# Hybrid state-space layer on one core: parameter queue, gate order, early products of the prompt, norm and masks at the change of group

## Chip, cores and metric

One Trainium2 chip, one core. The metric is the device time of one execution in microseconds (us): the median of the runs. A profile is one execution taken by the hardware profiler, with its own time.

## What is computed

One layer of a streaming encoder in fp32 on 640 token columns: 512 of a prompt (four tiles of 128) and 8 x 16 sampled ones (a fifth tile of 128). Width 1024. Cut to what matters:

```
x = x + 0.5 * swiglu(rmsnorm(x), ffn1)                       # FFN width 2816
u = rmsnorm(x); P = u @ w_in                                 # lru_x, lru_gate, z, xBC, dt, gate logits
A: y_lru = gelu(lru_gate) * RG_LRU(conv4(lru_x))             # then @ w_br_lru
B: x_s, B, C = silu(conv4(xBC))                              # 4 groups of 8 heads, state 128
   y = SSD_scan(x_s, dt, A, B, C, state) + D * x_s
   y = rmsnorm_per_group(y * silu(z))                        # then @ w_br_ssd
x = x + (sigmoid(gA) * branch_A + sigmoid(gB) * branch_B) @ w_out
x = x + 0.5 * swiglu(rmsnorm(x), ffn2);  out = rmsnorm(x)
```

The new states of both branches and the last rows of both convolutions are outputs as well.

## The kernel before

**Units.** All weights are streamed. A product in fp32 is taken as three products of cut operands, `w_hi·a_hi`, `w_lo·a_hi`, `w_hi·a_lo` (`products`, L648, on TensorE). One unit is 128 output channels by 640 columns: 8 weight tiles, three products, two halves of 320 columns, 48 matmuls. SyncE's queue (SP) loads the raw weights of a unit into one of two sides of `w_raw` (L341) when `w_lo` of the unit two before is made; ACT makes `w_hi` (L970), DVE makes `w_lo` (L1299). There are two output buffers `pu` in PSUM, so an output can begin only when the one two before has been consumed.

**Start.** SP issues the tokens (`x_rows`, L359), the first unit's weights in four pieces (L361), the second unit's (L341), then 19 small parameter transfers (L372 to L381), the last two of which, `d_skip`, read one number per head into 64 x 16 places each; then the loop over the FFN's units. TensorE waits for the parameters in `first_rows`, before it transposes the history of the convolutions (L714). POOL makes its masks first, and then waits until FFN 1 is done.

**Groups of branch B.** The order in a group g is a table, `FILL` (L47 to L63), which all engines follow. Four convolution units `xb(g,0..3)`; then `before`: the gate unit `z(g,0)` and the branch unit `br(g-1,0)` (two outputs, half a unit each, with the `y` of the group before); then for each prompt tile t `scores`, the units `beside[t]`, `inner`, the units `behind[t]`; then the sampled tile, the unit `sampled_unit`, and the states: `old_states` are transposed on TensorE (L892) into `pu`, copied by DVE to `h_t` (L1724), used (L902), and the new ones built (L914) and added by DVE to `h_a` or `h_b` (L1741). Units `gs(m)` are gate logits of the merge; ACT and DVE turn them into `gbuf` (L1575), one buffer, which goes out to memory before the next gate may write it.

A convolution unit is evicted by ACT (L1067 to L1070), DVE adds three taps (`xf<-ext,vec,xf`, L1293), ACT takes a tanh (L1189), DVE finishes the SiLU (`xf<-rtmp,xf`). A `z` unit is gated by ACT and DVE (`sz<-sz,pu`, L1293), which frees its output.

**Norm.** After the states of a group DVE multiplies `xf` by `sz` over all 640 columns (L1766), ACT squares, DVE adds the squares (L1314). In the next group, behind the second convolution (`k == 1`), TensorE sums over channels (L663), ACT takes `ln` and `exp` with a table load ahead of each (L986 to L992), DVE refines `rstd` (L1326 to L1329). `rstd` is then used on the outputs of `br` (L1599).

**POOL.** In a group it loads decays `es` (L533) and old states (L539), copies history for the convolutions (L491, L497), and for each tile builds the masked operands `m_hi` and `m_lo` (L580) that `scores` needs.

Of the kernel before, what the change touches and what calls it, by code (L numbers as in the profile page):

```python
# [102 lines left out]
TAIL_OUTS = 5  # L103
XB_AT = {name: n for n, name in enumerate(name for name in U_AT if name[0] == "xb")}
# [7 lines left out]
SQG = PAIRS  # L112
# [49 lines left out]
def layer(nc, x_prompt, x_sample, state_lru_conv, state_lru_h, state_ssd_conv, state_ssd_h,  # L162
# [7 lines left out]
    with ctx:  # L170
# [160 lines left out]
        def _(sp):  # L331
# [32 lines left out]
            rows = [(ssd_conv_w[0].rearrange("w (k p) -> (w k) p", p=P), 0, 0),  # L364
                    (ssd_conv_b[0].rearrange("(k p) -> k p", p=P), 0, V_SCB),
                    (lru_conv_b[0].rearrange("(k p) -> k p", p=P), 0, V_LCB),
                    (lru_conv_w[0].rearrange("w (k p) -> (w k) p", p=P), 1, V_LCW - 128)]
            for w, c in ((lru_b_rg, V_BR), (lru_b_ig, V_BI), (lru_lambda, V_LAM), (norm_ffn1_g, V_NF1),
                         (norm_mix_g, V_NMIX), (norm_ffn2_g, V_NF2), (ssd_norm_g, V_SNG), (b_gate, V_BG)):
                rows.append((w[0].rearrange("(k p) -> k p", p=P), 1, c - 128))  # L370
            for src, t, r in rows:
                sp.dma_start(vec_rows[r:r + src.shape[0], t, :], src).then_inc(s["params"], 16)  # L372
            sp.dma_start(hist_rows[:, 0:D_MODEL], state_lru_conv[0].rearrange("b w c -> (b w) c")).then_inc(s["params"], 16)
            sp.dma_start(hist_rows[:, D_MODEL:], state_ssd_conv[0].rearrange("b w c -> (b w) c")).then_inc(s["params"], 16)
            sp.dma_start(h0_rows[:, :], state_lru_h[0]).then_inc(s["params"], 16)
            for c, w in enumerate((ssd_dt_bias, ssd_A_log)):
                sp.dma_start(head_row[:, c, :], w.to_broadcast([P, HEADS])).then_inc(s["params"], 16)
            with nc.allow_non_contiguous_dma(reason="one number per head"):
                by_pair = ssd_D[0].rearrange("(q two) -> two q", two=2)
                for two in range(2):  # L380
                    sp.dma_start(d_skip[two * HD:(two + 1) * HD, :],  # L381
                                  by_pair[two:two + 1].to_broadcast([HD, GROUPS * PAIRS])).then_inc(s["params"], 16)
            assert len(rows) + 7 == N_PARAMS
# [64 lines left out]
        def _(pool):  # L448
# [29 lines left out]


# [47 lines left out]
            pool.wait_ge(s["htail_in"], 1 + 2 * KT)  # L527
            for g in range(GROUPS):
# [36 lines left out]
                if g:  # L565
                    pool.wait_ge(s["hs_out1"], g * 32)
                for t in range(NT):
# [7 lines left out]
                    le = le_mask[:, t // (NT - 1), :].unsqueeze(1).to_broadcast([P, HPG, P])  # L575
                    for part, dst in ((da_hr, m_hi), (da_lo, m_lo)):
                        col = part[:, t, g * HPG:(g + 1) * HPG]
                        if part is da_hr:
                            col = col.bitcast(F32)
                        pool.tensor_tensor(dst[:, :, :], col.unsqueeze(2).to_broadcast([P, HPG, P]), le,  # L580
                                           ALU.mult).then_inc(s["m_built"], 1)
# [4 lines left out]
                pool.wait_ge(s["ssd_p"], g * SP_GRP + SP * (NT - 1) + SP_SEG)  # L586
                load_state(1)
# [1287 lines left out]
```

## Time and profile before

| what | us |
|---|---|
| median of 3 runs | 2025.96 (2025.59 to 2028.82) |
| the profiled execution, its own time | 2023.61 |
| its span in the trace | 2022.0 |
| PE (TensorE matmul) busy | 1917.1, 95% of the span |
| DVE (VectorE) busy | 1148.7, 57% |
| ACT (ScalarE) busy | 627.3, 31% |
| POOL (GpSimd) busy | 181.0, 9% |

The mean granted clock of TensorE was 0.969 of full speed. Busy shares are means over all stages. In a row of the timeline, the bracket at the end says how long the engine idled before, and on what; idle time of an engine that does not set the end costs nothing.

### The profile page before, as it was taken

The page shows a single profiled execution, that of the slowest core. Times are in us where ns is not written, and L with a number is a line of the kernel's source. Part 1 is how long each engine was busy: PE and PEld are TensorE (multiplying, and loading weights), DVE is VectorE, ACT ScalarE, POOL GpSimd, SP SyncE. Part 2 cuts the span into 40 slices and gives each one's busy share as a digit, 9 for nine tenths or more (in the row PEclk, how much of TensorE's full clock was granted, in tenths as well). Part 3 has the DMA queues.
Part 4 walks back from the last instruction along what each step waited for, and adds up shares of the span by engine and source line. Part 5 has one row for each costly group of instructions (what it writes and reads, how often), then busy time and mean ns, then how long its engine had stood idle before and what let it go on. Part 6 is the DMA issues. An engine that isn't in the chain of part 4 may idle for free.

```text
span 2022.0 us, 31509 instructions
## 1 busy us (share of the span) xinstructions
PE 1917.1 (95%) x12827; PEld 1858.5 (92%) x12827; DVE 1148.7 (57%) x1343; ACT 627.3 (31%) x819; POOL 181.0 (9%) x241
## 2 busy tenths in 40 slices
PE   5999999999799999998999999899899999999997
PEld 5999999999699999988988897888799999999996
DVE  5443443345587766547768887787655433442444
ACT  4221332223477632214224222411333221221222
POOL 0000000000012121101221320220000000000000
PEclk8999999999899999999999998999899999999998
DMA  4222222222222323333233223223532222222222
GB/s 120 73 79 63 73 73 83 73 67 78 99 71 72 100 75 86 107 103 90 58 107 100 68 76 111 81 76 112 193 94 81 80 76 73 73 73 75 81 60 75
DMA packets 270395, 172.16 MB, mean 85 GB/s; under 512 B 8686, under 2 KB 261862, under 8 KB 270009
## 3 DMA queue, kind: packets, MB, share of 16 engines
q1 hardware_dynamic: 242668, 130.11, 22.5%
q0 software_dynamic: 6576, 26.26, 4.1%
q10 hardware_dynamic: 21072, 14.69, 2.3%
q8 instruction: 57, 0.93, 0.2%
q14 instruction: 22, 0.18, 0.0%
HBM read 150.54 MB, written 20.48 MB: 85 GB/s over the span
## 4 chain that ended last, share of the span: by engine, by line
PE 77%; DVE 11%; ACT 5%; issue 4%; DMA 3%; DVEq 0%; ACTq 0%; POOL 0%; SPq 0%; POOLq 0%
PE pu L648 69%; DVE xf L1293 2%; ACT w_hi L970 1%; DMA merged<-gate_spill 1%; PE pn L843 1%; DMA w_raw<-in_ffn_w_up_dram 1%; PE pn L853 1%; PE pn L902 1%; DVE w_lo L1299 1%; PE pn L871 1%; PE pu L892 1%; PE pn L875 1%; DMA gate_spill<-gbuf 1%; DVE squares L1293 1%; DVE xc L1293 0%
## 5 line engine op out<-in xcount | busy, mean ns | idle before, releaser
L1299 DVE TENSOR_TENSOR w_lo<-w_raw,w_hi 128x1024 fp32r<-128x1024 f32 x240 | 295.7, 1232 | 573.3 <-ACT w_hi L970 571.2
L648 PE MATMUL pu<-act_hi,w_hi 128*128 128x320 f32 x2336 | 543.6, 314 | 35.3 <-DVE ff_g L1355 12.7
L648 PE MATMUL pu<-act_lo,w_hi 128*128 128x320 f32 x2336 | 536.3, 311 | 2.3 <-DVE act_lo L1338 2.2
L648 PE MATMUL pu<-act_hi,w_lo 128*128 128x320 f32 x2336 | 535.8, 311 | 0.0
L970 ACT ACTIVATE w_hi<-w_raw 128x1024 fp32r<-128x1024 f32 x240 | 253.7, 1057 | 735.3 <-PE pu L648 691.3
L648 PEld LDWEIGHTS pu<-act_hi,w_hi 128*128 128x128 f32 x2336 | 395.5, 190 | 51.4 <-issue 23.5
L648 PEld LDWEIGHTS pu<-act_lo,w_hi 128*128 128x128 f32 x2336 | 393.6, 189 | 3.9 <-DVE act_lo L1338 3.5
L648 PEld LDWEIGHTS pu<-act_hi,w_lo 128*128 128x128 f32 x2336 | 394.4, 189 | 0.0
L648 PE MATMUL pu<-h_hi,w_hi 128*128 128x320 f32 x1056 | 241.6, 310 | 0.6 <-DVE ff_g L1355 0.6
L648 PE MATMUL pu<-h_lo,w_hi 128*128 128x320 f32 x1056 | 241.2, 310 | 0.0
L648 PE MATMUL pu<-h_hi,w_lo 128*128 128x320 f32 x1056 | 241.2, 310 | 0.0
L648 PEld LDWEIGHTS pu<-h_hi,w_hi 128*128 128x128 f32 x1056 | 177.1, 188 | 1.1 <-DVE ff_g L1355 0.9
L648 PEld LDWEIGHTS pu<-h_lo,w_hi 128*128 128x128 f32 x1056 | 177.1, 188 | 0.3 <-DVE h_lo L1364 0.3
L648 PEld LDWEIGHTS pu<-h_hi,w_lo 128*128 128x128 f32 x1056 | 177.0, 188 | 0.0
L1672 DVE TENSOR_TENSOR lmat<-lmat,cbm 128x1024 f32<-128x1024 f32 x20 | 90.0, 4502 | 2.7 <-ACT lmat L1214 0.4
L648 PE MATMUL pu<-yn_hi,w_hi 128*128 128x320 f32 x256 | 66.4, 343 | 19.7 <-DVE sz L1293 9.9
L648 PEld LDWEIGHTS pu<-yn_hi,w_hi 128*128 128x128 f32 x256 | 46.5, 203 | 25.6 <-DVE sz L1293 10.7
L648 PE MATMUL pu<-yn_lo,w_hi 128*128 128x320 f32 x256 | 61.7, 324 | 0.0
L648 PE MATMUL pu<-yn_hi,w_lo 128*128 128x320 f32 x256 | 61.6, 324 | 0.0
L1005 ACT ACTIVATE ff_t<-ff_g 128x640 f32<-128x640 f32 x44 | 32.5, 739 | 90.8 <-DVE ff_g L1355 90.8
L1293 DVE SCALAR_TENSOR_TENSOR xf<-ext,vec,xf 128x640 f32<-128x640 f32 x48 | 54.6, 1137 | 5.7 <-ACT xf L1070 4.2
L1293 DVE SCALAR_TENSOR_TENSOR ff_a<-ff_t,ff_g 128x640 f32<-128x640 f32 x44 | 36.3, 825 | 35.4 <-ACT ff_t L1005 35.4
(292 smaller groups left out, 1954.2 us busy)
## 6 DMA issues: line engine op xcount, KB each, us to landing
w_raw<-in_ffn_w_up_dram SPq DMA_DIRECT2D x87, 512.0 KB, 3.8
w_raw<-in_w_in_dram SPq DMA_DIRECT2D x73, 512.0 KB, 3.9
w_raw<-in_ffn_w_down_dram SPq DMA_DIRECT2D x32, 512.0 KB, 3.9
w_raw<-in_w_br_ssd_dram SPq DMA_DIRECT2D x16, 512.0 KB, 3.5
w_raw<-in_ffn_w_down_dram SPq DMA_DIRECT2D x16, 384.0 KB, 3.4
es<-e_spill POOLq DMA_DIRECT2D x40, 128.0 KB, 3.0
merged<-gate_spill POOLq DMA_DIRECT2D x8, 640.0 KB, 4.9
h_a<-in_state_ssd_h_dram POOLq DMA_DIRECT2D x8, 512.0 KB, 6.1
```

The costliest lines, as they stand in the source:

```text
L648: ins = pe.matmul(dst[:, h, :], w[:, side, c, :], a[:, k, h * HALF:(h + 1) * HALF], start=(at == 0), stop=(at == n - 1))
L843: ins = pe.matmul(pn[1][:, b, :], gt_r[:, t // (NT - 1), :], m[:, 4 * b:4 * b + 4, :].rearrange("p h l -> p (h l)"), start=(part == 0), st ...
L853: ins = pe.matmul(pn[0][r:r + HD, 0, (h // 2) * P:(h // 2 + 1) * P], xd[:, h, :], lmat[:, h, :], start=True, stop=True)
L871: ins = pe.matmul(pn[0][:, 1, q * P:(q + 1) * P], ht[:, 2 * q:2 * q + 2, :].rearrange("n a b -> n (a b)"), xft(g, 5)[:, t * P:(t + 1) * P] ...
L875: pe.matmul(pn[1][:, 1, :], b_tok[:, :], xdd[:, :, :].rearrange("p h d -> p (h d)"), start=True, stop=True).then_inc(s["ssd_p"], 1)
L892: ins = pe.transpose(pu[o % 2][:, b // 4, (b % 4) * P:(b % 4 + 1) * P], h0[qq][:, a, b, :], ident[:, :])
L902: ins = pe.matmul(pn[0][:, 1, q * P + b * DEC_L:q * P + (b + 1) * DEC_L], h0_t[:, a, b, :], xft(g, 5)[:, c:c + DEC_L], start=True, stop=True)
L970: act.activation(w_hi[:, side, :, :], w_raw[:, side, :, :], ACT.Copy).then_inc(s["w_hi_done"], 1)
L1005: act.activation(ff_t[:, :], ff_g[:, :], ACT.Tanh, scale=0.5).then_inc(s["ff_th"], 1)
L1293: return dve.scalar_tensor_tensor(out=dst, in0=a, scalar=scalar, in1=b, op0=op0, op1=op1)
L1299: dve.tensor_tensor(w_lo[:, side, :, :], w_raw[:, side, :, :], w_hi[:, side, :, :].bitcast(F32), ALU.subtract).then_inc(s["w_lo_done"], 1)
L1672: done(dve.tensor_tensor(lmat[:, :, :], lmat[:, :, :], cbm[:, :].unsqueeze(1).to_broadcast([P, HPG, P]), ALU.mult))
```

## The change

1. The 19 parameter transfers go out on POOL's queue, after its masks, no longer on SP's.
2. In groups 1 and 2 the gate that stood behind tile 3 stands behind tile 0; three branch units lie between the two gates.
3. The prompt's 512 columns of `xf * sz`, and the sum of their squares, are done beside the old states, after their first decay; the 128 sampled columns follow at the group's end in one pass, one square and four small adds. The second pair of new states is added ahead of the passes `xf<-xf,d_skip,es` of the sampled tile.
4. The norm of the group before stands behind the fourth convolution (`NORM_AT = 3`) on TensorE, ACT and DVE.
5. POOL builds the first tile's `m_hi`, `m_lo` at the end of the group before, and loads the second half of the old states before the tiles. `m_hi`, `m_lo` share memory with `h_t` now, and not with `h_b`; DVE waits for the last use of the masks before it copies old states.

```diff
-               [[("br", g - 1, 1)], [("br", g - 1, 2)], [("br", g - 1, 3)], [("gs", 2 * g - 2)]],
+               [[("gs", 2 * g - 2)], [("br", g - 1, 1)], [("br", g - 1, 2)], [("br", g - 1, 3)]],
...
+NORM_AT = PAIRS - 1
...
-SQG = PAIRS
+SQG = PAIRS + 1
...
-                sp.dma_start(vec_rows[r:r + src.shape[0], t, :], src).then_inc(s["params"], 16)
+                pool.dma_start(vec_rows[r:r + src.shape[0], t, :], src).then_inc(s["params"], 16)
...
+            def build_m(g, t):
+
+                if t or g:
+                    pool.wait_ge(s["ssd_p"], g * SP_GRP + SP * (t - 1) + SP_SEG if t else g * SP_GRP)
+                le = le_mask[:, t // (NT - 1), :].unsqueeze(1).to_broadcast([P, HPG, P])
+                for part, dst in ((da_hr, m_hi), (da_lo, m_lo)):
...
+            build_m(0, 0)
             for g in range(GROUPS):
...
+                load_state(1)
                 for t in range(NT):
...
-                pool.wait_ge(s["ssd_p"], g * SP_GRP + SP * (NT - 1) + SP_SEG)
-                load_state(1)
...
                     xbc_front(g + 1, 5)
                     xbc_last(g + 1, 5)
+                    build_m(g + 1, 0)
...
-                    if g and k == 1:
+                    if g and k == NORM_AT:
                         norm_sum(SQ_GRP + g * SQG)
...
-                    act.wait_ge(s["yz"], (g - 1) * SQG + q + 1)
+                    act.wait_ge(s["yz"], (g - 1) * SQG + SQG)
...
-                fill(sampled_unit + middle)
+                fill(sampled_unit)
+                for q in range(PAIRS):
+                    act.wait_ge(s["yz"], g * SQG + q + 1)
+                    square_tile(SQ_GRP + g * SQG + q, q % 2, xf[:, q, 0:SEQ])
+                fill(middle)
...
                 fill(sampled_unit)
+                sp_(NT - 1, SP_SEG)
                 old_states(0)
                 decay_in(NT - 1)
                 decay_states(0)
+                sv(NT - 2, SV_Y)
+                for q in range(PAIRS):
+                    dve.tensor_tensor(xf[:, q, 0:SEQ], xf[:, q, 0:SEQ], sz[:, q, 0:SEQ], ALU.mult).then_inc(s["yz"], 1)
+                clear_sum(g + 1)
+                for q in range(PAIRS):
+                    add_square(SQ_GRP + g * SQG + q, q % 2, SEQ)
...
-                outputs(NT - 1)
-                new_states(1)
+                outputs(NT - 1, lambda: new_states(1))
+                sv(NT - 1, SV_Y_LAST)
+                ys = xf[:, 0:PAIRS, SEQ:TOK]
+                dve.tensor_tensor(ys, ys, sz[:, :, SEQ:TOK], ALU.mult).then_inc(s["yz"], 1)
+                dve.wait_ge(s["sq_done"], SQ_GRP + g * SQG + SQG)
+                sampled_sum = rvar[:, SEQ:TOK]
+                for q in range(PAIRS):
+                    ins = dve.tensor_tensor(sampled_sum, sampled_sum, squares[:, 0, q * P:(q + 1) * P], ALU.add)
```

What the change moves, in the engines' own order. SP's queue at the start of the program, before (L359 and L361 are tokens and first weights, `vec_rows` to `d_skip` the parameters):

```order
L361 DMA w_raw<-in_ffn_w_up_dram 128x2x128 x4
L341 DMA w_raw<-in_ffn_w_up_dram 128x8x128
L372 DMA vec_rows<-in_ssd_conv_w_dram 96x128
L372 DMA vec_rows<-in_ssd_conv_b_dram 24x128
...
L377 DMA head_row<-in_ssd_dt_bias_dram 128x32
L377 DMA head_row<-in_ssd_A_log_dram 128x32
L381 DMA d_skip<-in_ssd_D_dram 64x16x1 x2
```

And after; the row that follows the branch into the loop is the third unit's weights:

```order
L361 DMA w_raw<-in_ffn_w_up_dram 128x2x128 x4
L341 DMA w_raw<-in_ffn_w_up_dram 128x8x128
L349 UNCONDITIONAL_BRANCH
L349 ISA
L341 ISA
L341 DMA w_raw<-in_ffn_w_up_dram 128x8x128
```

The parameters no longer stand ahead of the loop's loads on SP; the same 19 issues stand on POOL between its masks and the spill of `x`.

DVE in group 1, from the first old states to the end of the group, before (`bc` is the convolution unit of the next group that runs there):

```order
L1724 COPY h_t<-pu 128x1024 x2
L1731 TENSOR_TENSOR h_a<-h_a,es 128x1024 x2
L1299 TENSOR_TENSOR w_lo<-w_raw,w_hi 128x1024
L1293 SCALAR_TENSOR_TENSOR bc<-ext,vec,bc 128x640 x3
L1724 COPY h_t<-pu 128x1024 x2
...
L1680 TENSOR_TENSOR es<-es,pn 128x512
L1682 TENSOR_TENSOR es<-es,pn 128x512
L1293 SCALAR_TENSOR_TENSOR xf<-xf,d_skip,es 128x128 x4
L1741 TENSOR_TENSOR h_b<-h_b,pu 128x1024 x2
L1309 MEMSET rvar 128x640
L1766 TENSOR_TENSOR xf<-xf,sz 128x640 x2
```

And after:

```order
L1738 COPY h_t<-pu 128x1024 x2
L1745 TENSOR_TENSOR h_a<-h_a,es 128x1024 x2
L1766 TENSOR_TENSOR xf<-xf,sz 128x512 x4
L1321 MEMSET rvar 128x640
L1326 TENSOR_TENSOR rvar<-rvar,squares 128x512 x4
L1311 TENSOR_TENSOR w_lo<-w_raw,w_hi 128x1024
...
L1694 TENSOR_TENSOR es<-es,pn 128x512
L1755 TENSOR_TENSOR h_b<-h_b,pu 128x1024 x2
L1305 SCALAR_TENSOR_TENSOR xf<-xf,d_skip,es 128x128 x4
L1783 TENSOR_TENSOR xf<-xf,sz 128x4x128
L1787 TENSOR_TENSOR rvar<-rvar,squares 128x128 x4
```

Nine passes over the prompt's columns moved in front of the next weights' `w_lo`, and `h_b` moved ahead of the `xf` passes.

DVE behind the third convolution of group 2, before (`L1326` to `rstd` is the norm of group 1, already ahead of the third one's taps):

```order
L1326 TENSOR_SCALAR rvar<-pn 128x640
L1328 TENSOR_TENSOR squares<-rvar,rstd 128x640
L1329 TENSOR_TENSOR squares<-squares,rstd 128x640
L1293 SCALAR_TENSOR_TENSOR rstd<-squares,rstd 128x640
L1299 TENSOR_TENSOR w_lo<-w_raw,w_hi 128x1024
L1293 SCALAR_TENSOR_TENSOR xf<-ext,vec,xf 128x640 x3
L1293 SCALAR_TENSOR_TENSOR xf<-rtmp,xf 128x640
L1299 TENSOR_TENSOR w_lo<-w_raw,w_hi 128x1024
L1293 SCALAR_TENSOR_TENSOR xf<-ext,vec,xf 128x640 x3
L1293 SCALAR_TENSOR_TENSOR xf<-rtmp,xf 128x640
L1299 TENSOR_TENSOR w_lo<-w_raw,w_hi 128x1024
L1293 SCALAR_TENSOR_TENSOR sz<-sz,pu 128x640
```

And after, from the fourth convolution's taps:

```order
L1305 SCALAR_TENSOR_TENSOR xf<-ext,vec,xf 128x640 x3
L1305 SCALAR_TENSOR_TENSOR xf<-rtmp,xf 128x640
L1338 TENSOR_SCALAR rvar<-pn 128x640
L1340 TENSOR_TENSOR squares<-rvar,rstd 128x640
L1341 TENSOR_TENSOR squares<-squares,rstd 128x640
L1305 SCALAR_TENSOR_TENSOR rstd<-squares,rstd 128x640
L1311 TENSOR_TENSOR w_lo<-w_raw,w_hi 128x1024
L1305 SCALAR_TENSOR_TENSOR sz<-sz,pu 128x640
```

The norm moved past two convolutions and stands now between the fourth one and the gate `sz` of `z(2,0)`.

## Rows read from the trace of the kernel before

**Rows 1.** The page's first part: busy us, share of the span, instructions.
```profile
PE 1917.1 (95%) x12827; PEld 1858.5 (92%) x12827; DVE 1148.7 (57%) x1343; ACT 627.3 (31%) x819; POOL 181.0 (9%) x241
```

**Rows 2.** Waits of PE: waiting line, what released it: us in total, times, longest.
```profile
PE pu L892 <- DVE gbuf L1575: 10.1, 3, 4.3
PE pu L648 <- DVE sz L1293: 9.9, 3, 3.8
PE pu L648 <- DVE xf L1293: 8.9, 4, 3.5
...
PE pu L648 <- DVE h_b L1741: 4.8, 4, 2.0
```

**Rows 3.** Timelines (start, length, engine, line, operation) of SP, DVE, PE near the start.
```profile
16.63 1.44 SPq L381 DMA_DIRECT2D d_skip<-in_ssd_D_dram  x2
21.14 23.41 SPq L341 DMA_DIRECT2D w_raw<-in_ffn_w_up_dram  x3
...
29.85 0.82 DVE L1293 SCALAR_TENSOR_TENSOR rstd<-rtmp,rstd 128x640 f32<-128x640 f32 x1
42.78 1.22 DVE L1299 TENSOR_TENSOR w_lo<-w_raw,w_hi 128x1024 fp32r<-128x1024 f32 x1 [12.11 <-ACT w_hi L970]
...
44.79 0.90 PE L648 MATMUL pu<-act_hi,w_hi 128*128 128x320 f32 x2 [12.66 <-DVE ff_g L1355]
...
145.66 1.54 PE L714 MATMUL pn<-ident,hist_rows 24*128 24x24 f32 x22
```

**Rows 4.** DMA from 20 to 36 us: queue and issues; last, the page's issues.
```profile
q1 hardware_dynamic: 1673, 0.01, 4.6%
...
w_raw<-in_ffn_w_up_dram SPq DMA_DIRECT2D x2, 512.0 KB, 20.0
...
w_raw<-in_ffn_w_up_dram SPq DMA_DIRECT2D x87, 512.0 KB, 3.8
```

**Rows 5.** PE by windows: us, busy (count), granted clock, DMA share, GB/s.
```profile
44.80:52.00 7.20, 7.20 (x35) 0.67 0.51 146
943.00:949.00 6.00, 6.00 (x31) 0.72 0.37 93
...
1052.60:1060.00 7.40, 7.36 (x49) 0.77 0.17 61
1112.60:1119.00 6.40, 6.35 (x43) 1.00 0.34 96
```

**Rows 6.** Timeline of PE at the old states of groups 1 and 3.
```profile
1052.64 0.56 PE L892 MATMUL pu<-ident,h_a 128*128 128x128 f32 x3 [4.32 <-DVE gbuf L1575]
...
1388.35 0.88 PE L892 MATMUL pu<-ident,h_a 128*128 128x128 f32 x6 [1.94 <-DVE gbuf L1575]
```

**Rows 7.** Timelines of ACT and DVE: convolutions of group 0, then of group 2.
```profile
708.70 1.06 ACT L970 ACTIVATE w_hi<-w_raw 128x1024 fp32r<-128x1024 f32 x1 [0.79 <-PE pu L648]
...
714.21 0.74 ACT L1189 ACTIVATE rtmp<-xf 128x640 f32<-128x640 f32 x1 [2.86 <-DVE xf L1293]
...
1103.42 1.28 ACT L986 ACT_TABLE_LOAD   x1
...
1109.62 0.83 DVE L1293 SCALAR_TENSOR_TENSOR rstd<-squares,rstd 128x640 f32<-128x640 f32 x1
...
1117.74 5.76 DVE L1293 SCALAR_TENSOR_TENSOR xf<-ext,vec,xf 128x640 f32<-128x640 f32 x3 [0.42 <-ACT xf L1070]
```

**Rows 8.** Timeline of DVE at the old states of group 1, then of group 3.
```profile
1064.68 1.22 DVE L1299 TENSOR_TENSOR w_lo<-w_raw,w_hi 128x1024 fp32r<-128x1024 f32 x1 [6.88 <-ACT w_hi L970]
...
1395.62 1.23 DVE L1724 COPY h_t<-pu 128x1024 f32<-128x1024 f32 x1 [2.66 <-PE pu L892]
...
1404.23 0.69 DVE L1682 TENSOR_TENSOR es<-es,pn 128x512 f32<-128x512 f32 x1
1404.95 1.14 DVE L1293 SCALAR_TENSOR_TENSOR xf<-xf,d_skip,es 128x128 f32<-128x128 f32 x4
```

**Rows 9.** Groups of POOL by line: busy us, mean ns; idle before, by releaser.
```profile
L580 POOL TENSOR_TENSOR m_hi<-da_hr,le_mask 128x1024 fp32r<-128x1024 f32 x20 | 40.1, 2007 | 0.5
```

More of the change, by code:

```diff
@@ L363, in _ @@
             load(1, 0, 2, 0, cols(ffn1_w_up[0], FFN))
[L364 to L371, printed above, removed]
-                sp.dma_start(vec_rows[r:r + src.shape[0], t, :], src).then_inc(s["params"], 16)
[L373 to L383, printed above, removed]
             load_ffn(*FFNS[0], True)
@@ L477, in _ @@
             assert steps[0] == N_CONST, steps
+            rows = [(ssd_conv_w[0].rearrange("w (k p) -> (w k) p", p=P), 0, 0),
+                    (ssd_conv_b[0].rearrange("(k p) -> k p", p=P), 0, V_SCB),
+                    (lru_conv_b[0].rearrange("(k p) -> k p", p=P), 0, V_LCB),
+                    (lru_conv_w[0].rearrange("w (k p) -> (w k) p", p=P), 1, V_LCW - 128)]
+            for w, c in ((lru_b_rg, V_BR), (lru_b_ig, V_BI), (lru_lambda, V_LAM), (norm_ffn1_g, V_NF1),
+                         (norm_mix_g, V_NMIX), (norm_ffn2_g, V_NF2), (ssd_norm_g, V_SNG), (b_gate, V_BG)):
+                rows.append((w[0].rearrange("(k p) -> k p", p=P), 1, c - 128))
+            for src, t, r in rows:
+                pool.dma_start(vec_rows[r:r + src.shape[0], t, :], src).then_inc(s["params"], 16)
+            pool.dma_start(hist_rows[:, 0:D_MODEL], state_lru_conv[0].rearrange("b w c -> (b w) c")).then_inc(s["params"], 16)
+            pool.dma_start(hist_rows[:, D_MODEL:], state_ssd_conv[0].rearrange("b w c -> (b w) c")).then_inc(s["params"], 16)
+            pool.dma_start(h0_rows[:, :], state_lru_h[0]).then_inc(s["params"], 16)
+            for c, w in enumerate((ssd_dt_bias, ssd_A_log)):
+                pool.dma_start(head_row[:, c, :], w.to_broadcast([P, HEADS])).then_inc(s["params"], 16)
+            with nc.allow_non_contiguous_dma(reason="one number per head"):
+                by_pair = ssd_D[0].rearrange("(q two) -> two q", two=2)
+                for two in range(2):
+                    pool.dma_start(d_skip[two * HD:(two + 1) * HD, :],
+                                  by_pair[two:two + 1].to_broadcast([HD, GROUPS * PAIRS])).then_inc(s["params"], 16)
+            assert len(rows) + 7 == N_PARAMS
             pool.wait_ge(s["out_free"], O_DT)
@@ L574, in _ @@
                         load_decay(t)
[L575 to L581, printed above, removed]
+                        build_m(g, t)
                 if g in (1, 2):
@@ L1233, in _ @@
                         act.dma_start(h_dst[g * PAIRS + 2 * qq + a], h0[qq][:, a, :, :]).then_inc(s[f"hs_out{qq}"], 16)
+                act.wait_ge(s["yz"], g * SQG + SQG)
+                square_tile(SQ_GRP + g * SQG + PAIRS, 0, xf[:, 0:PAIRS, SEQ:TOK],
+                            squares[:, 0, 0:PAIRS * P].rearrange("p (q c) -> p q c", q=PAIRS))
                 fill(after)
-                for q in range(PAIRS):
-                    act.wait_ge(s["yz"], g * SQG + q + 1)
-                    square_tile(SQ_GRP + g * SQG + q, q % 2, xf[:, q, :])
                 if g < GROUPS - 1:
@@ L1689, in outputs @@
                         done(dve.tensor_tensor(hv, hv, pn[1][:, 1, :], ALU.add))
+                    if between:
+                        between()
                     for q in range(PAIRS):
```

32 lines of the change are left out of this document (17 added, 15 removed).

## The prediction

> **What bounds the kernel now.** I began with the busy shares [rows 1]: TensorE's matmuls fill 95% of the span, VectorE (DVE) 57%, ScalarE (ACT) 31%, GpSimd (POOL) 9%. The diff takes no product away, so only time in which TensorE idles, or runs at the lower clock after it idled, can be won. Next came TensorE's waits, summed by what released it [rows 2]: three of these sums are places that the diff touches. The 10.1 us on `gbuf` are the waits of the transposes of the old states for the group's second gate; the 9.9 us on `sz` and 8.9 us on `xf` are the waits around the convolution units at each change of group; 4.8 us on `h_b` end the groups. The largest single wait, 12.66 us, lies at the start [rows 3]. Third, the granted clock after such waits: the stretch behind the first runs at 0.67 of full speed, the one behind the longest wait on `xf` (3.5 us) at 0.72, the one behind a 4.32 us wait at 0.77, while the stretch behind a shorter wait on `xf` (the other three are 8.9 − 3.5 = 5.4 us together) has 1.00 [rows 5]. The clock falls from 2.4 to 1.2 GHz for part of such a stretch; a wait of about 4 us costs more than itself.
>
> **The start.** In [rows 3] SP issues the last two parameter transfers (`d_skip`, one number per head) at 16.63 us, and the weights of the third unit at 21.14 us. Between 20 and 36 us the chip moves next to nothing: 1673 packets of 0.01 MB, with the engines 4.6% busy, while the 512 KB load that usually takes 3.8 us takes 20.0 [rows 4]. The weights stand behind the tiny packets in one queue. ACT can cut them only then, DVE makes `w_lo` at 42.78, the FFN's gate product (`ff_g`) follows in its queue, and TensorE, whose output buffer that product frees, goes on at 44.79.
> With the parameters on POOL's queue the load issued at 21.14 should land near 25. Then the norm of the first unit comes last: DVE ends `rstd` at 29.85 + 0.82 = 30.67; from the start of `w_lo` to TensorE's start it is 44.79 − 42.78 = 2.01, so TensorE starts at 32.7 to 32.8 instead of 44.79. **12.0 us.** The idle time left is 12.66 − 12.0 = 0.7 us, which by [rows 5] costs no clock: of the 7.2 us at 0.67, 7.2 × 0.33 = **2.4** come back. Sum 14.4. The parameters are first needed by TensorE's transposes of the history, now at 145.66 [rows 3], after the change at 131. What POOL pays is 19 issues; the trace shows none of these on POOL, the two `d_skip` on SP took 1.44 us together [rows 3], so some 0.72 × 19 = 14 us by the dearest of them, in which POOL has nothing else to do. The load of the third unit is issued no earlier (it waits for `w_lo` of the first), so the shorter list on SP itself is worth nothing.
> The Trainium skill, "DMA: Bandwidth & Descriptors", section "Issuing engines are not separate DMA queues", speaks against this part: transfers started by several engines interleave on the same 16 engines, and only the issue time is saved. By it the term would be 0 instead of 14.4. The 4.6% of [rows 4] are on the other side: the load waited while the engines stood idle, so what it lacked was its place in the queue.
>
> **The gates.** In groups 1 and 2 two gates follow each other; the second uses the buffer that the first is still writing out, and the transposes wait 4.32 us in group 1 [rows 6]. In group 3 a branch unit stands between them already, and 1.94 us remain [rows 6]. Group 2's wait is what is left of the sum: 10.1 − 4.32 − 1.94 = 3.84. With three units between, I take 1.94 for both: 2.38 + 1.90 = 4.3 us. It could be nothing at all that remains (8.2), if it is still the spill. The clock behind: 7.4 us at 0.77 gives 1.7 for each of the two = 3.4. Together **7.7**. Which branch unit runs beside which tile has one answer: nothing, the same units run, all ready long before.
>
> **The change of group.** Here TensorE waits 9.9 + 8.9 = 18.8 us in three boundaries [rows 2]. Now the norm stands after the second convolution, in the middle of the chain convolution, SiLU; at the fourth one, DVE's three taps take 5.76 us [rows 7], where ACT waits only 2.86 us for them in group 0; POOL is building masked tiles then, and it builds one in 2.0 us [rows 9].
> After the change the norm stands behind the fourth convolution, and POOL's build comes earlier. I count from S, TensorE's start on the unit after that convolution. In group 0 that is 708.70 − 0.79 = 707.91, and the tanh of the convolution ends at 714.21 + 0.74 = 714.95, S + 7.04 [rows 7]. The norm lasts from ACT's table load at 1103.42 to the end of `rstd` at 1109.62 + 0.83 = 1110.45, 7.03 us [rows 7]. Then DVE has `w_lo` (1.22 [rows 3]) and `sz` (a pass over 128x640, 0.82) before the output of z comes free: S + 16.1. TensorE has meanwhile the norm's sum (four matmuls, I take 0.7), z and half of the branch unit. A unit is 48 matmuls; 43 take 6.35 us [rows 5], so 7.1 and 3.5: it reaches S + 11.4 and waits 4.7 us for `sz`. So the waits don't go; seven of them become three, 14.1 us instead of 18.8: **4.7**. One wait of over 3.5 us fewer (the first boundary has one on `xf` as well, 6.0 us at 0.72) gives 1.7: sum **6.4**.
> The bounds: if POOL's collision is all that there is and the norm hides, all 18.8 go and about 5 of clock with them (+17); if the norm's chain is stretched by 1.5 us each (an ACT cut in between costs 1.04 and DVE's next `w_lo` 1.22), the term falls to 2.
>
> **Old states and tail.** DVE gets nine passes over 512 columns, each at most the 0.69 us of `es` [rows 8], 6.2 us, beside the old states. In group 1 DVE idles there for 6.88 us, which covers it; in group 3 only 2.66 us are free [rows 8], so the next copy of the old states comes 3.6 us late, and TensorE's wait on `h_b` grows. On the other side the second new states now come ahead of the four `xf` passes of 1.14 us together [rows 8]. Group 3: +3.6 − 1.1 = +2.5; in the others I allow half a us of delay, so −0.6, −0.6, and −0.3 where less was waited: **1.0 lost**. The rest of the tail (one pass and four small adds for the sampled columns, the squares on ACT) lies beside the next group's first convolutions, or in group 3 beside the gate unit; cost 0, and if that cover is gone at most about 3 us in one place, since before it was nine full passes there.
>
> **Sum.** 14.4 + 7.7 + 6.4 − 1.0 = 27.5. The profiled execution took 2023.61 us, span 2022.0; it lies 2.35 below the median of 2025.96. 2023.6 − 27.5 = 1996.1; from the median 1998.5. I give **1997**.
>
> **Rivals.**
> *The weights stay late* (10%). Tiny packets are written slowly whichever queue holds them: if an engine can't take a weight packet while a four-byte one is under way, the third unit lands at about 41 as before. For it: 16 us for 0.01 MB; against it: 4.6% busy. The start gives 0 to 1: 1997 + 14 = 2011. This is the result that the skill's rule would give.
> *POOL's early build holds DVE's tail* (9%). It is released by the last use of the old states, just when DVE does `es`, `h_b` and the passes on `xf`; at the fourth convolution such a meeting stretched DVE's taps from 2.86 to 5.76. Price: two builds of 2.0 us, so 3.8 of DVE in groups 1 and 2, and 1.7 of clock behind each longer wait: 11 us, 2008. Against it: before new states come only passes with one operand in PSUM. In group 0 a further unit covers it.
> The Trainium skill, "SBUF — State Buffer", section "Who interferes with whom", says that a DVE instruction with two SBUF inputs contends with a GpSimd instruction that reads SBUF, and one with at most one doesn't; by that this rival costs nothing before the new states. The taps of [rows 7] agree with the first half; no row here shows the second.
> *Slower: the parameters come too late* (3%). POOL's queue takes the 2048 four-byte packets one by one. Before, 1673 of them went in 16 us, 9.6 ns each. They must be in at 131; the gain is gone if the last comes 27.5 us later, at 158, that is 140 us after its start at 18, or 68 ns each: 7 times slower. At ten times it is 18 + 197 = 215, 84 late, less 27.5 won: 2080.
> *The gates keep their waits* (5%), if the 4.32 is not the buffer but the gate's own chain: 7.7 less, 2005.
>
> **How the numbers follow.** Forecast 73%, the rivals 10, 9, 3 and 5. In the forecast the unknowns are the boundary (2 to 17), the gate's rest (±4) and the old states (−2 to +3): 1987 to 2004. The range must take in two of the rivals: **1987 to 2011**. About 0.2% (4 us) is what a measurement of this kernel can tell from no change; from 2026 that is 2022 to 2030, and nothing but the slower rival, or three misses at once, comes there. Faster 0.95, same 0.02, slower 0.03.
>
> **What will show it.** At the start: the third load lands in under 6 us, TensorE's wait under 1 us near 32, clock 1.00 behind it. Gates: waits on `gbuf` near 2 us in groups 1 to 3. Boundaries: no wait on `xf`, one of 4 to 5 us on `sz` each, no taps of 5.76. Group 3: `h_b` over 4 us. It is wrong if the third load takes more than 10 us, if TensorE waits for the parameters at its transposes of the history, if waits on `sz` exceed 6 us, or if new waits on `h_b` or `xf` of over 3 us stand in groups 1 and 2.

## The result: 12 us faster, where 29 were forecast

The changed kernel takes 2014.23 us in the median of four runs (2005.02 to 2015.61); the kernel before, run beside it, 2026.48 (2025.59 to 2028.82). The ratio is 0.993, with a 95% interval of 0.9903 to 0.9956. The forecast was 1997 in a range of 1987 to 2011, so the time lies just outside, on the slow side, next to the price of the first rival (2011).

The profiled execution of the changed kernel is its fastest run: 2005.02 us at a mean granted clock of 0.974, while its other runs had 0.965 to 0.968 and took 2013 to 2016 (the kernel before has 0.969 in its profile, and 0.962 to 0.968 in its runs beside the experiments below). Set against the 2023.61 of before, this one profile would show 18.6 us; 6.7 of them are TensorE's busy time, 1910.4 where it was 1917.1 for the same instructions, which is the clock of that run. I read its waits from it; of the clock I speak by an experiment that differs in part 1 only and whose profile was taken at 0.969 (`e3_params_on_sp`, below).

The page of the changed kernel, first part, as [rows 1]:

```profile
PE 1910.4 (95%) x12827; PEld 1851.3 (92%) x12827; DVE 1143.8 (57%) x1363; ACT 629.0 (31%) x823; POOL 193.9 (10%) x260
```

The waits of TensorE, as [rows 2]: waiting line, what released it, us in total, times, longest.

```profile
PE pu L656 <- DVE ff_g L1367: 14.0, 2, 13.4
PE pu L656 <- DVE sz L1305: 11.2, 3, 3.7
...
PE pu L900 <- DVE gbuf L1587: 5.8, 3, 1.9
...
PE pu L922 <- DVE h_t L1738: 3.7, 3, 2.9
```

TensorE's idle time is 2003.4 − 1910.4 = 93.0 us, against 2022.0 − 1917.1 = 104.9. The waits on `gbuf` fell from 10.1 to 5.8, those of the changes of group from 9.9 + 8.9 to 11.2, the waits on `h_b` gave place to smaller ones on `h_t`. But the wait at the start is still there, a little longer. The timeline there (start, length, engine, line, operation, idle time before and its releaser), to set beside [rows 3]:

```profile
41.72 1.06 ACT L978 ACTIVATE w_hi<-w_raw 128x1024 fp32r<-128x1024 f32 x1 [14.30 <-DMA w_raw<-in_ffn_w_up_dram]
...
44.92 0.90 PE L656 MATMUL pu<-act_hi,w_hi 128*128 128x320 f32 x2 [13.39 <-DVE ff_g L1367]
```

The DMA view, to set beside [rows 4]: an issue from 14 to 20 us; then, from 20 to 36 us, the queues (packets, MB, share of the 16 engines' time; `q0` is POOL's, `q1` SP's) and an issue. In a row of issues, KB each and the median of the us to landing stand last:

```profile
d_skip<-in_ssd_D_dram POOLq DMA_DIRECT2D x2, 4.0 KB, 18.2
...
q0 software_dynamic: 37, 0.00, 65.6%
q1 hardware_dynamic: 211, 0.11, 2.2%
...
w_raw<-in_ffn_w_up_dram SPq DMA_DIRECT2D x2, 512.0 KB, 19.7
```

The two loads of `d_skip`, 4 KB each, take 18.2 us on POOL's queue, and the weights, with nothing slow ahead of them in SP's queue now, land 19.7 us after their issue, as before (20.0). The same pieces that were 1673 packets and 4.6% of the time on SP's queue are 37 packets and 65.6% on POOL's: neither figure can be compared between the two queues.

### The profile page after: what moved, and what is told of

It reads as the page before. It is cut to its first block, busy times and chain, and to the rows that moved or that the text cites. A ratio compares the mean times of both kernels' runs of the same rounds, so it can differ in the third digit from the quotient of the medians.

```text
span 2003.4 us, 31545 instructions
## 1 busy us (share of the span) xinstructions
PE 1910.4 (95%) x12827; PEld 1851.3 (92%) x12827; DVE 1143.8 (57%) x1363; ACT 629.0 (31%) x823; POOL 193.9 (10%) x260
## 4 chain that ended last, share of the span: by engine, by line
PE 82%; DVE 9%; ACT 4%; issue 3%; DMA 2%; POOL 0%; DVEq 0%; ACTq 0%; SPq 0%; POOLq 0%
PE pu L656 74%; PE pn L851 1%; DMA w_raw<-in_ffn_w_up_dram 1%; PE pu L922 1%; PE pn L910 1%; ACT w_hi L978 1%; PE pn L861 1%; DMA merged<-gate_spill 1%; PE pn L879 1%; DVE w_lo L1311 1%; PE pn L883 1%; DVE squares L1305 1%; DVE xc L1305 0%; DVE bc L1305 0%; PE pn L753 0%
## 5 line engine op out<-in xcount | busy, mean ns | idle before, releaser
L1311 DVE TENSOR_TENSOR w_lo<-w_raw,w_hi 128x1024 fp32r<-128x1024 f32 x240 | 299.8, 1249 | 558.2 <-ACT w_hi L978 556.9
L656 PEld LDWEIGHTS pu<-act_hi,w_hi 128*128 128x128 f32 x2336 | 393.9, 189 | 39.6 <-issue 19.7
L656 PE MATMUL pu<-yn_hi,w_hi 128*128 128x320 f32 x256 | 66.1, 341 | 21.6 <-DVE sz L1305 11.2
L547 POOL DMA_DIRECT2D es<-e_spill x40 | 25.1, 632 | 249.4 <-PE pn L851 244.9
```

The source lines that it names most:

```text
L547: pool.dma_start(es[two * HD:(two + 1) * HD, t % 2, :, :], rows[two:two + 1].to_broadcast([HD, PAIRS, P])).then_inc(s[f"es_in{t % 2}"], 16)
L656: ins = pe.matmul(dst[:, h, :], w[:, side, c, :], a[:, k, h * HALF:(h + 1) * HALF], start=(at == 0), stop=(at == n - 1))
L1311: dve.tensor_tensor(w_lo[:, side, :, :], w_raw[:, side, :, :], w_hi[:, side, :, :].bitcast(F32), ALU.subtract).then_inc(s["w_lo_done"], 1)
```

## Experiments

Theory T at this point: `d_skip`, read one number at a time, is 2048 pieces of four bytes, and they hold the DMA engines themselves; the queue they stand in does not matter. All changes of time below are medians; each kernel ran beside the kernel before, and the ratio with its interval is to that.

### The start: `e1_dskip_rows`, `e2_before_dskip`, `e3_params_on_sp`, `e11_dskip_twice`

The edit of the first two reads whole rows; the second half of the partitions reads from one number further on, so that one column index serves both halves:

```diff
-        d_skip = sb(ctx, "d_skip", [P, GROUPS * PAIRS])
+        d_skip = sb(ctx, "d_skip", [P, HEADS])
...
-                    pool.dma_start(d_skip[two * HD:(two + 1) * HD, :],
-                                  by_pair[two:two + 1].to_broadcast([HD, GROUPS * PAIRS])).then_inc(s["params"], 16)
+            for two in range(2):
+                pool.dma_start(d_skip[two * HD:(two + 1) * HD, 0:HEADS - two],
+                            ssd_D[:, two:].to_broadcast([HD, HEADS - two])).then_inc(s["params"], 16)
...
-d_skip[:, g * PAIRS + q:g * PAIRS + q + 1]
+d_skip[:, 2 * (g * PAIRS + q):2 * (g * PAIRS + q) + 1]
```

> The changed kernel with one edit: the two d_skip loads read whole rows of 32 and 31 numbers per partition (128 pieces of about 128 bytes) instead of one number at a time (2048 pieces of 4 bytes); still on POOL's queue. Theory T (the four-byte pieces hold the DMA engines, whichever queue issues them): the third unit's weights land about 4 us after their issue at 21, TensorE's wait of 13.39 us near 45 us becomes about 0.7, and with the clock behind it some 14 us go: 2014 becomes about 2000. Rival U (the weights are late for a reason of their own, in SP's queue or in what it waits for): the wait stays at 13 us and the time at 2014.

Measured: 1998.91 us, ratio 0.9864 (0.9843 to 0.9885), 15.3 less than the changed kernel. Its timeline of TensorE at the start:

```profile
32.61 0.57 PE L654 MATMUL pu<-act_hi,w_hi 128*128 128x320 f32 x2 [0.65 <-DVE ff_g L1365]
```

Its issues from 20 to 36 us:

```profile
w_raw<-in_ffn_w_up_dram SPq DMA_DIRECT2D x3, 512.0 KB, 3.7
```

The weights land in 3.7 us, TensorE goes on at 32.61 after 0.65 us. This is, to a tenth, what the prediction had worked out for the start (32.7 to 32.8, 0.7 us of wait); only it is another edit that gives it. With it the time, 1998.91, comes within 2 us of the forecast of 1997; as the terms of the sum are off in both directions (below), that is luck.

The kernel before with that edit, its parameters still on SP's queue:

> The kernel before with the same edit of the two d_skip loads, which stay on SP's queue with the other parameters. Theory T: the wait of 12.66 us falls to about 1, as nothing slow stands ahead of the weights, and 2026 becomes about 2012, without any move to POOL's queue. Rival Q (a parameter list ahead of the weights in SP's queue costs by itself): the wait stays above 5 us.

Measured: 2010.02 us, ratio 0.9917 (0.9895 to 0.9939), 17 less than before. The wait is the same 0.65 us:

```profile
33.34 0.57 PE L646 MATMUL pu<-act_hi,w_hi 128*128 128x320 f32 x2 [0.65 <-DVE ff_g L1353]
```

So neither the list of 19 transfers nor SP's queue costs TensorE anything at this place; the form of two of them costs all of it.

The changed kernel with part 1 alone undone (`sp.dma_start` for `pool.dma_start` in the 19 issues, in their old place):

> The changed kernel with the 19 parameter loads back on SP's queue, one number at a time as before: part 1 alone is undone. Theory T: the wait near 45 us is 12.5 to 13.5 as in both kernels, and the time is that of the changed kernel, 2014 within 3. Rival (the queue move gained something that another place gave back): 2020 or more.

Measured: 2013.13 us, ratio 0.9921 (0.9892 to 0.995), the wait 13.12 us. Part 1 is worth nothing either way.

The last of this group doubles the suspected cost: a second tile gets the same two loads once more.

```diff
...
-                for two in range(2):
-                    pool.dma_start(d_skip[two * HD:(two + 1) * HD, :],
...
+                for dst in (d_skip, d_skip2):
+                    for two in range(2):
+                        pool.dma_start(dst[two * HD:(two + 1) * HD, :],
...
```

> The changed kernel with the two d_skip loads of one number at a time issued twice, the second pair into a tile that nobody reads: 4096 pieces instead of 2048. Theory T (the pieces hold the DMA engines at a fixed price each; the weights land when the last is through): the wait of 13.4 us near 45 us grows by the time of 2048 pieces, 16 to 19 us, to about 30, and 2014 becomes 2030 to 2034. Rival (only the first pieces matter, or the queues share the engines evenly): the wait grows by less than 5 us.

Measured: 2033.93 us, ratio 1.0043 (1.0025 to 1.0061). TensorE at the start:

```profile
64.79 0.90 PE L658 MATMUL pu<-act_hi,w_hi 128*128 128x320 f32 x2 [32.45 <-DVE ff_g L1369]
```

The issues from 20 to 36 us:

```profile
w_raw<-in_ffn_w_up_dram SPq DMA_DIRECT2D x2, 512.0 KB, 39.8
```

The wait grew by 32.45 − 13.39 = 19.06 us for 2048 more pieces, 9.3 ns each, near the 16 us for 1673 (9.6 ns) of [rows 4], though that was another queue. Weights that are issued later on another queue stand behind them all the same. What theory T forecast came in all four runs. That it is the DMA engines which the pieces hold, and not something else that all these transfers share, is argued: `e1_dskip_rows` changes the number and the size of the pieces at once, and no run parts the engines from the memory at either end.

### The change of group: `e5_norm_second`, `e7_masks_late`, `e6_norm_after_z`, `e12_dskip_norm_second`

The prediction gave the norm's new place and the early masks one common term. These runs part them. First the norm back behind the second convolution, masks still early:

```diff
-NORM_AT = PAIRS - 1
+NORM_AT = 1
```

> The changed kernel with one edit: the norm stands behind the second convolution again (NORM_AT 1), all else as changed, so POOL's masks are still early and the taps of the fourth convolution should take 2.7 us. My working for the boundary (the norm's place is what is worth 4.7 to 6.4 us): waits on xf of 2.3 to 3.5 come back, 7 to 9 us, and sz still waits some: 2014 becomes 2016 to 2021. Rival M (the gain comes from the masks being early, not from the norm's place): xf 7 to 9 us, but the waits on sz fall from 3.7 to about 1 each, so idle time is the same and the time 2011 to 2016.

Measured: 1999.51 us, ratio 0.986 (0.9843 to 0.9876): 14.7 us **faster** than the changed kernel. My working fell, and the rival M with it in its numbers: the waits on `sz` fall to 0.80 each, as M had it, but of the waits on `xf` only 1.1 us come back, three of 0.4. DVE and TensorE at the boundary of groups 1 and 2:

```profile
1096.04 1.22 DVE L1311 TENSOR_TENSOR w_lo<-w_raw,w_hi 128x1024 fp32r<-128x1024 f32 x1
1097.18 2.72 DVE L1305 SCALAR_TENSOR_TENSOR xf<-ext,vec,xf 128x640 f32<-128x640 f32 x3
...
1103.30 2.73 DVE L1305 SCALAR_TENSOR_TENSOR xf<-ext,vec,xf 128x640 f32<-128x640 f32 x3 [0.42 <-ACT xf L1078]
...
1109.80 0.56 PE L656 MATMUL pu<-yn_hi,w_hi 128*128 128x320 f32 x2 [0.80 <-DVE sz L1305]
```

The fourth convolution's taps take 2.73 us here, not 5.76 as in [rows 7], and TensorE waits 0.80 us on `sz`, not 3.8. With the early masks and the shorter tail of DVE, the norm has room in the middle of the four convolutions; behind the fourth it does not. The masks' part is shown by the next run; no run here takes the early `y` out of this form. The size needs care: the two profiled executions, both at 0.974, differ by 2005.02 − 1996.12 = 8.9 us, of which 93.0 − (1994.5 − 1909.3) = 7.8 are idle time. The rest of the 14.7 is not placed. The changed kernel gains from the masks, and gives a good part of that back by the norm's place.

The masks back to their old place, the norm behind the fourth convolution as changed (`build_m(0, 0)` and `build_m(g + 1, 0)` taken out):

```diff
                     if t > 0:
                         load_decay(t)
-                        build_m(g, t)
+                    build_m(g, t)
```

> The changed kernel with one edit: POOL builds a group's first masked tile behind the fourth convolution's history again. My reading (two passes of DVE with both operands in SBUF meet POOL's build): the fourth convolution's taps take about 5.8 us instead of 2.7, each wait on sz grows from 3.7 to about 6.8, so 9 us of idle time and some clock: 2014 becomes 2021 to 2027. Rival M2 (with the norm behind the fourth convolution the build falls beside other work): unchanged, 2012 to 2016.

Measured: 2021.7 us, ratio 0.9971 (0.9958 to 0.9983), 7.5 slower than the changed kernel. DVE, POOL and TensorE at the same boundary:

```profile
1111.08 6.70 DVE L1303 SCALAR_TENSOR_TENSOR xf<-ext,vec,xf 128x640 f32<-128x640 f32 x3 [0.43 <-ACT xf L1076]
...
1113.33 1.91 POOL L538 TENSOR_TENSOR m_hi<-da_hr,le_mask 128x1024 fp32r<-128x1024 f32 x1
1115.18 1.90 POOL L538 TENSOR_TENSOR m_lo<-da_lo,le_mask 128x1024 fp32r<-128x1024 f32 x1
...
1127.63 0.90 PE L654 MATMUL pu<-yn_hi,w_hi 128*128 128x320 f32 x2 [7.71 <-DVE sz L1303]
```

Taps of 6.70 us over POOL's 3.8, and 7.7 to 7.8 us of wait in each of three boundaries instead of 3.7: the collision is what the prediction took it for. These waits grew by 12.0 us and the time by 7.5; the difference is not placed.

Now the norm one unit later still, behind `z(g,0)`, whose output it need not hold up; only the eviction of the branch unit uses `rstd`. The base is `e1_dskip_rows`; the same edit on all three engines, here TensorE's:

```diff
-                    if g and k == NORM_AT:
-                        norm_sum(SQ_GRP + g * SQG)
-                fill(before)
+                fill(before[:1])
+                if g:
+                    norm_sum(SQ_GRP + g * SQG)
+                fill(before[1:])
```

> The kernel e1_dskip_rows (changed kernel, d_skip read by rows) with the norm one unit later, behind z(g,0), ahead of the branch unit's eviction, which alone needs it. If the wait on sz of 3.73 us is the norm's chain standing ahead of sz in DVE's queue, it goes, and a wait of 1 to 2.5 us on the branch's output (acc_ssd) takes its place: 5 us less in three boundaries, 1999 becomes 1991 to 1996. Rival (the chain is only moved: the same wait comes at the unit after the scores): 1997 to 2001.

Measured: 1979.02 us, ratio 0.9755 (0.9739 to 0.9772), 19.9 below `e1_dskip_rows`, more than expected, and the fastest kernel of this study. DVE at the boundary of groups 1 and 2:

```profile
1094.49 1.23 DVE L1310 TENSOR_TENSOR w_lo<-w_raw,w_hi 128x1024 fp32r<-128x1024 f32 x1 [1.03 <-ACT w_hi L977]
1095.63 0.81 DVE L1304 SCALAR_TENSOR_TENSOR sz<-sz,pu 128x640 f32<-128x640 f32 x1
1097.43 0.83 DVE L1337 TENSOR_SCALAR rvar<-pn 128x640 f32<-128x640 f32 x1 [0.98 <-ACT squares L996]
```

`sz` stands ahead of the norm, and TensorE has no wait of 0.3 us or more at any of the three boundaries. Idle time falls from 1997.0 − 1916.3 = 80.7 to 1982.7 − 1915.0 = 67.7, 13.0 us. The clock behind the waits recovers too. TensorE by windows (us, busy, granted clock, DMA share, GB/s), behind the three waits on `sz` of `e1_dskip_rows`:

```profile
940.40:947.00 6.60, 6.60 (x35) 0.74 0.28 79
1104.50:1111.00 6.50, 6.49 (x34) 0.75 0.29 81
1267.20:1274.00 6.80, 6.78 (x35) 0.75 0.28 80
```

And in `e6_norm_after_z`, at a place like the second of these:

```profile
1100.00:1106.00 6.00, 5.99 (x41) 1.00 0.10 34
```

Three times 6.6 us at 0.75 are 5 us lost, and 13 + 5 = 18 would be most of the 19.9. But in these two profiled executions, both at a mean of 0.972, TensorE's busy time falls by 1.3 us only (1916.3 to 1915.0): what is won behind these waits is for the greater part lost elsewhere in that execution of `e6_norm_after_z` (1984.3 us; the kernel's other runs, at 0.975, took 1977 to 1980). So 13 us are shown, and the clock's part is an estimate.

Whether the second place and the start add up:

> e1_dskip_rows (changed kernel, d_skip by rows) with the norm behind the second convolution, as in e5_norm_second. If the two effects add: 1999.5 less the 14 to 15 us of the start, 1985, some 5 us above e6_norm_after_z, whose boundaries have no wait left. Rival (they overlap): 1990 or more.

Measured: 1985.95 us, ratio 0.9807 (0.9792 to 0.9822). They add, and the place behind `z` is 7 us better by the medians than the one behind the second convolution.

### The gates: `e4_gates_adjacent`, `e9_z_gates_adjacent`

`FILL` of before in the changed kernel (the two lines of the diff taken back):

> The changed kernel with the order of FILL of before: the two gates of groups 1 and 2 follow each other again. My term: the waits on gbuf in groups 1 and 2 go from 1.94 back to about 4, 4.3 us in idle and up to 3.4 us of lower clock behind them: 2014 becomes 2018 to 2022. Rival (the wait is the gate's own chain, or the clock term is not real): 2014 to 2018, the clock unchanged.

Measured: 2010.9 us, ratio 0.9929 (0.9907 to 0.9952), which can't be told from the changed kernel's 0.993. The waits say why: those on `gbuf` are 7.9 us in sum, where group 1 has 4.01 and group 2 still 1.94, so 2.1 come back; but the waits on `h_t` fall from 3.7 to 0.5, and idle time is 2008.8 − 1916.8 = 92.0 us, no more than the changed kernel's 93.0. The waits, as [rows 2]:

```profile
PE pu L900 <- DVE gbuf L1587: 7.9, 3, 4.0
...
PE pu L922 <- DVE h_t L1738: 0.5, 2, 0.3
```

So I made the same edit on the kernel without the waits at the boundaries, `e6_norm_after_z`:

> The kernel e6_norm_after_z with the order of FILL of before: the two gates of groups 1 and 2 adjacent. My term for the gates, 7.7 us (4.3 idle, 3.4 of clock): 1979 becomes 1985 to 1988. Rival (as e4_gates_adjacent suggested, where one wait of the two grew to 4.0 and the other stayed 1.94): 2 us of idle time in one group, 1979 becomes 1979 to 1983.

Measured: 1983.73 us, ratio 0.9797 (0.9783 to 0.981), against 0.9755 (0.9739 to 0.9772): slower by 4.7 us by the medians, by 0.0042 × 2026 = 8.5 by the ratios. TensorE at the old states of groups 1 and 2:

```profile
1027.30 1.97 PE L899 MATMUL pu<-ident,h_a 128*128 128x128 f32 x8 [4.18 <-DVE gbuf L1586]
...
1186.60 1.09 PE L899 MATMUL pu<-ident,h_a 128*128 128x128 f32 x8 [1.94 <-DVE gbuf L1586]
```

Idle time there is 1977.7 − 1905.5 = 72.2 us, 4.5 more than in `e6_norm_after_z`, of which 2.2 are the longer wait on `gbuf`. The order of the gates is worth about 5 us there, and nothing that shows in the changed kernel. Only one of the two groups has the longer wait; why group 2 doesn't, in either kernel, I haven't settled.

### The early `y`: `e10_z_y_late`, `e8_norm_z_last_late`

`e6_norm_after_z` with the prompt's products, squares and sums at the group's end again; in `e10` in all groups, in `e8` in the last one only:

```diff
-                if g < GROUPS - 1:
-                    prompt_y()
...
                 outputs(NT - 1, lambda: new_states(1))
-                if g == GROUPS - 1:
-                    prompt_y()
+                prompt_y()
```

(The lines show how `e10` differs from `e8`; ACT's squares move with them.)

> e6_norm_after_z with the prompt's y and its squares at the group's end in all four groups (part 3 undone, but for the place of the second new states). My working: beside the old states it costs 1.0 us on balance, so without it 1979 becomes 1977 to 1980. Rival (the tail is late for the next group's convolutions once the norm is out of their way): waits on xf of 1 us or more at the first convolutions, 1983 or more.

Measured: 1988.41 us, ratio 0.9816 (0.9799 to 0.9833): 9.4 us slower by the medians. The waits that the rival named are there, at the first convolutions of groups 2 and 3, and a third one in the last group:

```profile
1071.06 0.53 PE L654 MATMUL pu<-act_hi,w_hi 128*128 128x320 f32 x2 [1.66 <-DVE xf L1307]
1232.39 0.53 PE L654 MATMUL pu<-act_hi,w_hi 128*128 128x320 f32 x2 [2.06 <-DVE xf L1307]
...
1379.52 2.36 PE L669 MATMUL pn<-rvar,ones 128*128 128x320 f32 x4 [3.39 <-DVE rvar L1792]
```

Idle time grew by (1986.8 − 1915.0) − 67.7 = 4.1 us; the rest of the 9.4 is not placed.

> e6_norm_after_z with one more edit: in the last group alone the prompt's y and its squares stand at the group's end again. My term for the last group (9 passes too many beside the old states, 2.9 us of wait on h_t): that wait goes, a wait on h_b of about 1 us comes back, and 1 to 2 us go against e6. Rival (the chain to the last norm, 5.5 us of wait on yn, grows by what is moved): same or up to 4 us slower than e6.

Measured: 1981.67 us, ratio 0.9774 (0.9757 to 0.9791), not to be told from `e6`. The wait on `h_t` of 2.31 us is gone, a wait of 3.35 on `rvar` comes, and the one on `yn` falls from 5.50 to 4.56: the rival's chain, at no net cost.

## Why the prediction was wrong

**The start: the step that failed.** It is "With the parameters on POOL's queue the load issued at 21.14 should land near 25". I took the 4.6% in [rows 4] as proof that the engines were free and the queue was what blocked. The share counts the time that packets took; the pieces of four bytes passed at 9.6 ns each whatever that share says, and next to nothing passed beside them: on POOL's queue too, no more than 0.11 MB of weights moved from 20 to 36 us. ACT got the third unit's weights at 41.72, not near 25. Of the 14.4 us the change got −0.7 (a wait of 13.39 us for one of 12.66). The first rival said so, at 10%, with 2011; its mechanism, an engine that can't take a weight packet while a four-byte one is under way, fits the runs but is not shown by them.
The Trainium skill, "DMA: Bandwidth & Descriptors", section "Issuing engines are not separate DMA queues", had spoken against this part, and I had set the row against it. That the same engines serve all queues, so that a move between them gains nothing, agrees with the runs: `e3_params_on_sp` and the changed kernel differ by 1.1 us. That the transfers interleave is hardly to be seen here: the 0.11 MB are a tenth of what was asked for.

**What remains** of the sum without the start is 27.5 − 14.4 = 13.1 us, and 2026.48 − 2014.23 = 12.25 were measured. That the sum came out is luck: boundaries and old states gave 5.6 us of idle time more than was booked, and 5.1 us of clock did not come. By its terms:

- *Gates, idle time:* 1.94 us remained in both groups, as taken, 4.3 us won on `gbuf`. But the reading that it is the order of the gates holds for half of it: with the old order (`e4_gates_adjacent`) 2.1 us come back, in group 1 only, and shorter waits on `h_t` make up for them. In the changed kernel the term of 7.7 is not borne out; what shortened group 2's wait is open.
- *Boundaries, idle time:* three waits on `sz` of 3.73 us where 4.7 was worked out, and none on `xf`: 18.8 − 11.2 = 7.6 won, not 4.7. ACT, DVE and TensorE at the boundary of groups 1 and 2 of the changed kernel:

```profile
1096.72 1.06 ACT L978 ACTIVATE w_hi<-w_raw 128x1024 fp32r<-128x1024 f32 x1 [0.80 <-PE pu L656]
...
1111.18 0.81 DVE L1305 SCALAR_TENSOR_TENSOR sz<-sz,pu 128x640 f32<-128x640 f32 x1
...
1112.05 0.56 PE L656 MATMUL pu<-yn_hi,w_hi 128*128 128x320 f32 x2 [3.73 <-DVE sz L1305]
```

  With S, TensorE's start on the unit behind the fourth convolution, at 1096.72 − 0.80 = 1095.92, `sz` ends at 1111.99, S + 16.1, as worked out to a tenth. It is TensorE that arrives later: its wait begins at 1112.05 − 3.73 = 1108.32, S + 12.4, not S + 11.4. Yet the reading behind it was half wrong: I treated the norm's place as a gain, and it is a loss beside its old place once the masks are early (14.7 us by the medians, 7.8 in idle time). The bound "if POOL's collision is all that there is and the norm hides, all 18.8 go" came true in another kernel, `e6_norm_after_z`.
- *Clock:* 3.4 + 1.7 = 5.1 us were booked, and none is left in the sum. `e3_params_on_sp` (part 1 undone, profile at 0.969 as before's) has 2011.5 − 1917.7 = 93.8 us of idle time, 11.1 less than before, and TensorE busy for 1917.7, where it was 1917.1. Behind the waits that went, the clock did recover; but three of 3.7 us still cost 1.7 each (estimated from `e1_dskip_rows`: 6.6 us at 0.75), and beside the old states of `e3_params_on_sp` it is low with no wait of 3 us or more. TensorE from the old states to the new ones of groups 0 to 3, the kernel before and then that one (us, busy, granted clock, DMA share, GB/s):

```profile
845.00:872.00 27.00, 24.98 (x168) 0.88 0.34 91
1052.00:1081.00 29.00, 27.16 (x169) 0.82 0.27 78
1222.00:1251.00 29.00, 28.13 (x168) 0.76 0.26 79
1388.00:1408.00 20.00, 17.62 (x124) 0.91 0.33 96
...
845.00:872.00 27.00, 24.51 (x160) 0.81 0.30 85
1048.00:1077.00 29.00, 26.75 (x178) 0.88 0.32 90
1213.00:1240.00 27.00, 26.48 (x168) 0.83 0.32 91
1374.00:1394.00 20.00, 16.07 (x111) 0.83 0.30 88
```

  In groups 1 and 2 the clock rose as was booked, from 0.82 and 0.76 to 0.88 and 0.83: of 5.2 + 7.0 us lost 3.5 + 4.6 are left, 4.1 us won where 3.4 were forecast. In groups 0 and 3 it fell, from 0.88 and 0.91 to 0.81 and 0.83, and takes 1.9 + 1.6 = 3.5 us back. These are single executions (the changed kernel's profile has 0.87 in group 0, and 0.78 in group 3). What lowers it there, and why it differs from run to run, stays open.
- *Old states and tail:* 1.0 us lost was the forecast; the waits on `h_b` and `h_t` together fell from 4.8 + 1.0 to 0.4 + 3.7, 1.7 us won. In the last group 2.94 us on `h_t` took the place of 2.04 on `h_b`, 0.9 more, not the 2.5 that were worked out. The forecast missed that a shorter tail helps the next group's convolutions: in `e6_norm_after_z`, with nothing else in their way, the kernel without it is 9.4 us slower by the medians, 4.1 of them idle time (`e10_z_y_late`).
- *POOL's early build* (second rival): it falls beside `es` and `h_b` in group 1 of the changed kernel, and costs nothing there:

```profile
1064.71 2.01 POOL L538 TENSOR_TENSOR m_hi<-da_hr,le_mask 128x1024 fp32r<-128x1024 f32 x1 [9.83 <-PE pn L910]
1066.69 1.89 POOL L538 TENSOR_TENSOR m_lo<-da_lo,le_mask 128x1024 fp32r<-128x1024 f32 x1
...
1065.01 0.69 DVE L1692 TENSOR_TENSOR es<-es,pn 128x512 f32<-128x512 f32 x1
1066.45 2.35 DVE L1755 TENSOR_TENSOR h_b<-h_b,pu 128x1024 f32<-128x1024 f32 x2
```

  `es` takes its 0.69 us, as in [rows 8], with POOL at work beside it; both passes have one operand in PSUM. The taps, with both in SBUF, took 6.70 beside the same build in `e7_masks_late`, 2.73 without it. So this case now shows both halves of the rule of the Trainium skill, "SBUF — State Buffer", section "Who interferes with whom".
  Ahead of group 0 the early build does hold DVE up, where the prediction had "a further unit covers it":

```profile
680.57 2.92 DVE L1311 TENSOR_TENSOR w_lo<-w_raw,w_hi 128x1024 fp32r<-128x1024 f32 x1
...
679.93 2.47 POOL L538 TENSOR_TENSOR m_lo<-da_lo,le_mask 128x1024 fp32r<-128x1024 f32 x1
...
686.44 0.54 PE L656 MATMUL pu<-act_hi,w_hi 128*128 128x320 f32 x2 [0.81 <-DVE bc L1305]
```

  The `w_lo` of that place takes 1.23 us in `e7_masks_late`, where the build is late, and TensorE has no wait on `bc`; the price here is 0.8 us.

The parameters' lateness (third rival) played no part: TensorE has no wait of 0.3 us at its transposes of the history.

## What to carry to other kernels

Before a slow transfer is moved to another queue, look at its pieces: here a load of single numbers held back what another queue issued, so a change of its form won 15 us and a change of its place nothing. When two edits share a term (here the early masks and the norm's place), cost each with the other left out; one may pay for the other's loss. And compare two profiles only at about the same granted clock, or take busy time and idle time apart: a clock that rises behind one wait (4.1 us here) can fall elsewhere (3.5 us).

## What the runs showed of the hardware that I had not expected

- 2048 pieces of four bytes hold 512 KB of weights back for 16 to 19 us, 9.3 to 9.6 ns a piece, on the same queue or another. The busy share of the DMA view shows 4.6% for them on SP's queue, with 1673 packets from 20 to 36 us, and 65.6% on POOL's, with 37.
- The three waits of 3.73 us in `e1_dskip_rows` were each followed by 6.5 to 6.8 us at a mean clock of 0.74 to 0.75; the runs of `e1_dskip_rows`, with three such waits, had a mean clock of 0.969 to 0.972, those of `e6_norm_after_z`, without them, 0.972 to 0.975.
